# Decoder step: moving the softmax maxima and the turned outputs within the sample loop

## The edit

On TensorE, the maxima are turned behind the last weighing chunk and no longer between the sixth and the seventh, and the spread of the maxima stands behind four of the nine groups of the first score half and no longer behind one. On VectorE, the turned outputs of the sample before are taken ahead of the last page turn and no longer behind it. The numbers of instructions stay the same.

```diff
                 if more:
                     turn_chunk(b + 1, 6)
-                    turn_chunk(b + 1, 7)
                 if b:
                     latent_out(1 - par, b - 1)
+                if more:
+                    turn_chunk(b + 1, 7)
                 inv_sum(par)
...
-                score_half(b, 0, range(1))
+                score_half(b, 0, range(4))
                 if prev:
                     max_spread(1 - par)
-                score_half(b, 0, range(1, 9))
+                score_half(b, 0, range(4, 9))
...
                 if prev and not last:
                     for c in range(4, NCH):
-                        if c == 6:
-                            max_turn(par)
                         weigh_chunk(b - 1, c)
-                elif not last:
+                if not last:
                     max_turn(par)
```

## What the kernel has to compute

```python
def mla_sample(q_nope, q_rope, c_new, kr_new, c_past, kr_past, w_uk, w_uv):
    ...
    q_abs = jnp.einsum('bthn,chn->bthc', q_nope, w_uk)
    s_past = jnp.einsum('bthc,bsc->bhts', q_abs, c_past) + jnp.einsum('bthr,bsr->bhts', q_rope, kr_past)
    ...
    s = jnp.concatenate([s_past.astype(jnp.float32), s_new], -1) * scale
    p = jax.nn.softmax(s, axis=-1).astype(c_new.dtype)
    o_lat = jnp.einsum('bhts,bsc->bthc', p[..., :past], c_past) + jnp.einsum('bhtu,buc->bthc', p[..., past:], c_new)
    return jnp.einsum('bthc,chv->bthv', o_lat, w_uv).reshape(b, t, MLA_HEADS * V_DIM)
```

## Where the time went without the edit

| what | value |
|---|---|
| median of 3 runs | 1009.57 us (1007.57 to 1011.45) |
| profiled execution, its own time | 1018.73 us |
| its span | 1016.8 us |
| TensorE (PE) busy | 971.4 us, 96% |
| VectorE (DVE) busy | 672.7 us, 66% |
| ScalarE (ACT) busy | 396.1 us, 39% |
| sample loop, from first to last score | 403.5 to 509.6 us |
| 443 to 456 us: PE, DVE, ACT busy of 13 us | 12.20, 10.97, 4.42 us |

### One profiled run, no edit

One profiled execution on the slowest core, in us unless ns is written; L12 is line 12 of the kernel. 1 busy time (PEld: TensorE's weight loads), 2 busy tenths in 40 slices (PEclk: granted clock), 3 DMA queues, 4 the chain that ended last, 5 costly groups with the idle time before them and its releaser, 6 DMA issues.

```text
span 1016.8 us, 22255 instructions
## 1 busy us (share of the span) xinstructions
PE 971.4 (96%) x9135; PEld 896.2 (88%) x9135; DVE 672.7 (66%) x1070; ACT 396.1 (39%) x881; POOL 39.1 (4%) x44
## 2 busy tenths in 40 slices
PE   5999999989999997799999999999999999999996
PEld 5999999977989896456579999999999999999995
DVE  7747754875556556888746668697773335767567
ACT  4522433425152434233332413566651124565331
POOL 0000000000000011333100000000000000000000
PEclk9999999999999998899999999999999999999998
DMA  9541466041405145999463744214333332332643
GB/s 259 171 118 33 105 150 154 17 110 37 122 26 152 42 145 186 365 359 355 170 211 105 252 122 127 76 51 124 83 94 93 91 100 79 105 102 58 191 114 132
DMA packets 174918, 136.89 MB, mean 135 GB/s; under 512 B 18723, under 2 KB 162952, under 8 KB 170472
## 3 DMA queue, kind: packets, MB, share of 16 engines
q1 hardware_dynamic: 166586, 93.47, 33.1%
q0 software_dynamic: 5760, 37.75, 9.9%
q10 hardware_dynamic: 2502, 4.68, 1.3%
HBM read 124.18 MB, written 11.80 MB: 134 GB/s over the span
## 4 chain that ended last, share of the span: by engine, by line
PE 79%; DVE 12%; issue 5%; ACT 2%; DMA 1%; DVEq 0%; another core or an unknown queue 0%; POOL 0%; SPq 0%; ACTq 0%; POOLq 0%
PE PS L2094 33%; PE PS L2807 8%; PE PS L2347 7%; PE PS L2869 6%; PE PS L2582 3%; PE PS L2525 3%; PE PS L2702 2%; DVE w_lo L1257 2%; PE PS L2105 2%; PE PS L2392 1%; PE PS L2142 1%; PE PS L2231 1%; PE PS L2451 1%; PE PS L2373 1%; PE PS L2384 1%
## 5 line engine op out<-in xcount | busy, mean ns | idle before, releaser
L1257 DVE TENSOR_TENSOR w_lo<-w_raw,w_hi 128x2048 fp32r<-128x2048 f32 (+3 forms) x65 | 125.9, 1937 | 59.4 <-ACT w_hi L708 47.9
L2094 PE MATMUL PS<-x_hi,w_hi 128*128 128x262 f32 (+1 forms) x704 | 152.3, 290 | 0.7 <-DVE w_lo L1257 0.7
L708 ACT ACTIVATE w_hi<-w_raw 128x2048 fp32r<-128x2048 f32 (+3 forms) x59 | 94.6, 1603 | 147.3 <-PE PS L2094 88.3
L2094 PE MATMUL PS<-x_lo,w_hi 128*128 128x262 f32 (+1 forms) x704 | 148.7, 285 | 0.0
L2094 PE MATMUL PS<-x_hi,w_lo 128*128 128x262 f32 (+1 forms) x704 | 148.4, 284 | 0.0
L2094 PEld LDWEIGHTS PS<-x_hi,w_hi 128*128 128x128 f32 x704 | 112.4, 189 | 3.7 <-issue 1.6
L2094 PEld LDWEIGHTS PS<-x_lo,w_hi 128*128 128x128 f32 x704 | 112.0, 189 | 0.0
L2094 PEld LDWEIGHTS PS<-x_hi,w_lo 128*128 128x128 f32 x704 | 111.8, 189 | 0.0
L2347 PE MATMUL PS<-x_hi,w_hi 128*128 128x262 f32 (+1 forms) x256 | 78.6, 307 | 0.0
L2347 PE MATMUL PS<-x_hi,w_lo 128*128 128x262 f32 (+1 forms) x256 | 73.4, 287 | 0.0
L2347 PE MATMUL PS<-x_lo,w_hi 128*128 128x262 f32 (+1 forms) x256 | 73.3, 286 | 0.0
(11 more groups left out here) (389 smaller groups left out, 2369.8 us busy)
## 6 DMA issues: line engine op xcount, KB each, us to landing
w_raw<-in_w_ffn_in_dram SPq DMA_DIRECT2D x44, 512.0 KB, 4.6
w_raw<-in_w_in_dram SPq DMA_DIRECT2D x37, 512.0 KB, 6.9
w_raw<-in_w_ffn_out_dram SPq DMA_DIRECT2D x28, 320.0 KB, 3.7
w_raw<-in_w_o_dram SPq DMA_DIRECT2D x12, 512.0 KB, 4.9
w_raw<-in_w_ffn_out_dram SPq DMA_DIRECT2D x16, 384.0 KB, 3.9
gate_scratch<-gate_out ACTq DMA_DIRECT2D x8, 524.0 KB, 3.0
gates<-gate_scratch SPq DMA_DIRECT2D x8, 524.0 KB, 8.8
x_T_scratch<-x_sum_T SPq DMA_DIRECT2D x1, 2144.0 KB, 7.5
```

The costliest lines, as they stand in the source:

```text
L708: nc.scalar.activation(WH[:, at_, ks], RAW[:, at_, ks], ACT.Copy).then_inc(s_whi, 1)
L1257: V.tensor_tensor(WL[:, at_, ks], RAW[:, at_, ks], WH[:, at_, ks].bitcast(F32), ALU.subtract).then_inc(s_wsplit, 1)
L2094: last = T.matmul(PS[:, bank, 0:n], w[:, par, kw + k, m * P:(m + 1) * P], x[:, k0 + k, half * n:(half + 1) * n], start=start and k == 0 an ...
```

## Measured

New time over old: 1.0026, so close to no change.

| what | before | after |
|---|---|---|
| median of 7 runs | 1009.57 us (1007.57 to 1011.45) | 1011.52 us (1010.97 to 1014.54) |
| ratio to before, 95% interval | | 1.0026 [1.0014, 1.0038] |
| profiled execution, its own time | 1018.73 us | 1011.43 us |
| its span | 1016.8 us | 1009.5 us |
| TensorE (PE) busy | 971.4 us | 963.7 us |

The change makes the kernel slower by 0.26%, about 2.6 us; the medians lie 1.95 us apart. The first trace of the kernel before speaks the other way: its span is 7.3 us longer than that of the changed kernel. That execution took 1018.73 us, while all timed runs of this kernel in this study lie between 1007.54 and 1013.75 us. It is no typical one, and a second trace of the kernel before was taken (first experiment); the readings by sample compare with that one.

A forecast was written before the change was run, and what follows sets the result against it. TensorE was taken to set the pace, some 13.7 us a sample. Two samples losing 0.5 us and four up to 0.25 us, less 1 us saved, gave 0 to +1 us: 1010.2 us, range 1004.5 to 1015.5.

The forecast's parts named there:

- the kernel would stay within 0.5%, a little slower: Whole kernel: 0 to +1 us, predicted 1010.2 us; chance within 0.5% 0.52, slower 0.26, faster 0.22.
- a later turn of the maxima saves about 0.15 us a sample: TensorE's weight load around the turn: most idle time is drain, paid anyway behind the last chunk; about 1 us saved in all.
- the exponentials come about 0.95 us later, against 0.4 us to spare: Spread of the maxima: three score groups 0.75 us plus turn 0.2 us; TensorE waits about 0.5 us in samples without stalls.
- this holds for two samples, and four lose at most 0.25 us: Sample loop: two samples lose 0.5 us; four, with ScalarE starting 1.73 us after the spread began, up to 0.25 us.
- taking the outputs ahead of the last page turn is neutral: VectorE's order: should cost nothing, as the last page turn now ends just when the second score half wants it.
- The two ways out of the range: Sample loop: lag following the spread plus late last page turn, 1016 us; or the stall vanishing, 1004 us.
- A lag of 1.7 us in every sample: ScalarE's start follows the spread late and the last page turn comes late: about 1 us a sample, 1016 us.
- a stall vanishing with the move: ScalarE's late start after the spread of the maxima disappears when the spread moves: 1004 us.

The follow-up runs named there:

- first experiment: The kernel before, with no edit, run once more for a second trace: 1006.66 us, span 1004.9 us.

## Afterwards

### Why the prediction was right in direction and low in size

The main cause: the change brings the spread of the maxima, which starts the eight exponentials on ScalarE, 0.66 us closer to the spread of the sums, which needs their results (1.54 us of TensorE's work up to the turned outputs in place of 2.20 us), and the exponentials had only 0.15 us to spare. TensorE now stands idle until they are done, 3.0 us over seven samples. With two of the eight exponentials left out, the changed kernel falls from 1.0026 to 1.0004 of the time before, and the old kernel with the same cut stays at 0.9999. TensorE's clock does not explain the difference: at a mean granted clock of 0.991 four runs of the changed kernel took 1010.97 to 1011.52 us, and thirteen runs of the kernel before 1007.54 to 1011.06 us, seven of these at most 1008.46 us.

- **That the kernel would stay within 0.5%, a little slower: right.** Forecast were 1010.2 us, range 1004.5 to 1015.5, and a loss of 0 to 1 us; measured are 1011.52 us, a ratio of 1.0026 [1.0014, 1.0038], a loss of 2.0 us by the medians and 2.6 us by the ratio.
- **That a later turn of the maxima saves about 0.15 us a sample, because the drain ahead of it is paid behind the last chunk anyway: right in size.** The stretch with the last four weighing chunks fell from 2.26 to 1.86 us, and the turn costs 0.19 us at its new place: 0.21 us saved. The idle time of the weight load ahead of the turn halved, from 5.2 to 2.6 us over six samples, and that behind the last chunk stayed at 0.84 us a sample; that a drain is behind this idle time was not tested.
- **That the exponentials come about 0.95 us later, against 0.4 us to spare, so that TensorE waits 0.5 us in a sample without stalls: right mechanism, and the number right by luck.** The stretch from the turned outputs to the spread sums grew from 0.91 to 1.42 us, by 0.51 us. But both terms were too large by some 0.25 to 0.3 us, and the errors cancel. The 0.95 us hold about 0.2 us for the turn of the maxima, which delays the turned outputs as well (3.08 to 3.27 us behind the new row) and so takes no cover away; the three score groups took away 0.66 us. And the 0.4 us were read in a sample whose turned outputs took 1.08 us in place of 0.91 us, as the distance from ScalarE's next instruction to the sums; the spare time was 0.15 us.
- **That this holds for two samples, and four lose at most 0.25 us: the step that failed.** The one trace read had samples 12.9 to 14.2 us apart, in four of which ScalarE began 1.6 to 1.7 us after the spread started. They were taken for the rule. In a second trace of the same kernel ScalarE begins 0.42 us after it in all six samples looked at, with samples 11.6 to 12.9 us apart, and the changed kernel waits in all seven samples with a predecessor. The sum should have been seven at 0.51 us less six at 0.21 us, 2.3 us, in place of 0 to 1 us.
- **That taking the outputs ahead of the last page turn is neutral: right, as far as the runs can tell.** With this part undone the ratio was 1.0025 [1.0012, 1.0038], with it 1.0026 [1.0014, 1.0038]. In one sample of the changed kernel the last page turn starts at 443.00 us and takes 1.21 us, and the second score half begins at 444.50 us.
- **The two ways out of the range did not occur.** A lag of 1.7 us in every sample, or a stall vanishing with the move, were to give 1016 or 1004 us. The changed kernel's ScalarE starts 0.41 us after the start of the spread.

Neither move on TensorE is free by itself. With the spread alone put behind four score groups the kernel took 1.0022 of the time before, and TensorE waited 3.5 us for the exponentials. With the maxima alone turned late it took 1.0014, and TensorE waited 2.0 us at the spread for VectorE. Together the ratio is 1.0026; the intervals are too wide to tell this from the sum of the two. The traces tell it: a sample without gaps took 11.62 us before, 12.26 us with the spread alone, 12.03 us with the turn alone and 11.93 us with both. The three score groups ahead of the spread cover the wait for VectorE, and the time they cover is then missing ahead of the sums.

### What to carry to other kernels

Where an engine hands a value through others and back, count how much of its own work lies between handing over and taking back: moving the hand-over later closes one gap and opens one at the take-back, unless the chain had that much to spare. Read the spare time in several samples that run without stalls, and take off what the way back itself needs: of 0.36 us between ScalarE's next row and the spread of the sums, 0.20 us were still there when TensorE waited, so not spare. Look first whether the profiled execution's own time lies within the timed runs; here it was 1018.73 us against at most 1013.75 us, and the late starts read in it came back in no other trace. A cut of the suspected work in both versions prices such a wait without touching the order.

### What the runs showed of the hardware that was not expected

The same program ran its sample loop at different paces. In the first trace of the kernel before, ScalarE started its part 1.73 us after the start of the spread at 445.25 us, and TensorE had gaps inside the first score half, of which the profile names no releaser:

```profile
446.96 0.63 PE L2525 MATMUL PS<-pages_T,q_blocks 128*32 128x128 f32 x12 [0.33 <-issue]
```

In a second trace of the same program it went like this (timeline):

```profile
437.71 0.38 PE L2556 MATMUL PS<-sm,square_consts 8*128 8x8 f32 x2
...
438.02 1.74 PE L2525 MATMUL PS<-pages_T,q_blocks 128*32 128x128 f32 x56
438.13 0.18 ACT L1000 ACTIVATE sm<-PS 128x8 f32<-128x8 f32 x1
```

ScalarE follows at once, and 56 matmuls start without a gap. Why the first trace has this lag stays open.

Samples differ in length in every trace: in the changed kernel 11.93 and 12.05 us, then 13.30, 13.99 and 13.44 us from one new row weighed to the next. Two things in the traces go with the longer ones.

One is the clock of TensorE. In the trace of the changed kernel the granted clock was 0.50, the lower of its two levels (1.2 and 2.4 GHz), from 469 to 472 us, inside the sample of 13.99 us. Just before, TensorE had stood idle 0.35 us for the exponentials and was busy 0.72 us of the microsecond from 468 us. Against the sample of 11.93 us its matmuls slip by about 1.5 us there, an estimate from their starts. In the second trace of the kernel before the granted clock was 1.00 from 425 to 487 us. Whether the change brings such stretches more often is not shown.

The other is gaps of TensorE that the profile calls "issue", as this one of 1.36 us in the sample of 13.44 us of the changed kernel (from the chain that ended last: start, length, what):

```profile
487.79 1.36 issue
489.15 0.17 PE PS L2545
```

They are not spread at random. Between 420 and 500 us the eight traces of this study have 22 gaps of over 0.1 us (0.15 to 1.73 us long), in which TensorE neither multiplies nor loads weights and the profile names no releaser, the first score halves of the first trace apart. All 22 stand at one of six places of TensorE's program, the same in every kernel: at its recorded instruction number 8051, 8307, 8563, 8819, 9331 or 9843 in order of start, counted from 0 with the waiting instructions in. These numbers are 256 or 512 apart. Which of the six have a gap, and of what length, differs from trace to trace. No experiment here was made on the cause, and it stays open. The Trainium skill (Runtime: NRT & Kernel Launch, "Instruction fetch mechanics") tells of instructions fetched by DMA in blocks of 16 KiB, 256 instructions each, with the cost of crossing into the next block mostly hidden. The page of the profile has an instruction queue with 51 packets and 0.84 MB, some 16 KB each, which agrees with the size, and the gaps are spaced by that count; whether the gaps are such fetches, no run here shows.
